# Order of gate, up and down products on TensorE in a seven-product FFN

**Trace summary.** The page is one execution under the profiler, slowest core; times in us unless marked ns, Lnnn a source line. Parts: engine busy times, 40 slices in busy tenths (PEclk is TensorE's granted clock), DMA queues, the critical chain, the costliest instruction groups (busy, mean ns, idle before and its releaser), DMA issues. The chain is left out here.

```text
span 3189.5 us, 45350 instructions
## 1 busy us (share of the span) xinstructions
PE 3041.1 (95%) x14318; PEld 2477.7 (78%) x14318; DVE 2117.2 (66%) x2759; ACT 1240.5 (39%) x2151; POOL 2277.8 (71%) x1954
## 2 busy tenths in 40 slices
PE   6999999998989999999999999999999989999999
PEld 6777776777977888888776767777776778888887
DVE  6485665777874445445545667887874777778787
ACT  4322766134631001001243447767763333333333
POOL 3584766673398888888642358888887668788788
PEclk9999999999999999999999999999999999999999
DMA  6367321557631111111122451111113311121113
GB/s 240 108 198 201 91 59 65 210 160 273 220 105 47 59 53 46 59 53 46 59 89 82 138 164 42 40 48 45 37 37 129 119 57 47 56 62 55 44 59 135
DMA packets 141260, 306.15 MB, mean 96 GB/s; under 512 B 37152, under 2 KB 70176, under 8 KB 141024
## 3 DMA queue, kind: packets, MB, share of 16 engines
q1 hardware_dynamic: 127968, 261.28, 26.2%
q10 hardware_dynamic: 13184, 43.52, 4.4%
HBM read 255.87 MB, written 48.82 MB: 96 GB/s over the span
## 5 line engine op out<-in xcount | busy, mean ns | idle before, releaser
L1593 POOL TENSOR_TENSOR a_pl<-a_p,a_ph 128x512 fp32r<-128x512 f32 x320 | 454.9, 1447 | 84.0 <-ACT a_p L1538 84.0
L164 PE MATMUL ps<-a_q,a_k 97*128 97x512 f32 x960 | 270.2, 394 | 0.7 <-POOL a_v L1605 0.7
L1537 ACT ACTIVATE a_ph<-ps 128x512 fp32r<-128x512 f32 x320 | 192.7, 602 | 168.5 <-PE ps L164 167.9
L1969 POOL TENSOR_TENSOR wlo<-raw,whi 128x512 fp32r<-128x512 f32 x140 | 203.1, 1466 | 74.1 <-ACT whi L2438 68.6
L1436 DVE TENSOR_REDUCE a_top<-ps 128x1 f32<-128x512 f32 x256 | 171.9, 686 | 90.5 <-PE ps L1353 88.8
L164 PE MATMUL ps<-mixed_hi,l_whi 128*128 128x512 f32 (+1 forms) x544 | 206.8, 380 | 10.8 <-POOL l_wlo L139 4.8
L3329 POOL TENSOR_TENSOR l_wlo<-l_raw,l_whi 128x512 fp32r<-128x512 f32 x154 | 200.3, 1300 | 12.8
L164 PEld LDWEIGHTS ps<-a_q,a_k 97*128 97x128 f32 x960 | 177.8, 189 | 38.6 <-POOL a_v L1605 1.6
L164 PE MATMUL ps<-mixed_lo,l_whi 128*128 128x512 f32 (+1 forms) x544 | 205.5, 378 | 0.0
L164 PE MATMUL ps<-mixed_hi,l_wlo 128*128 128x512 f32 (+1 forms) x544 | 205.3, 377 | 0.0
L4132 DVE SCALAR_TENSOR_TENSOR residual<-ps,mod,residual 128x512 f32<-128x512 f32 x176 | 132.0, 750 | 108.7 <-PE ps L164 108.6
(11 more groups left out here) (453 smaller groups left out, 9258.2 us busy)
## 6 DMA issues: line engine op xcount, KB each, us to landing
l_raw<-in_w_ffn SPq DMA_DIRECT2D x132, 512.0 KB, 3.8
raw<-in_w_ffn SPq DMA_DIRECT2D x46, 512.0 KB, 3.6
l_row<-in_mod_t ACTq DMA_DIRECT2D x32, 512.0 KB, 4.4
f_vraw<-in_mod_t ACTq DMA_DIRECT2D x24, 512.0 KB, 4.1
a_k<-scratch_k SPq DMA_DIRECT2D x32, 320.0 KB, 6.9
f_raw<-in_w_in SPq DMA_DIRECT2D x16, 512.0 KB, 5.2
l_raw<-in_w_out SPq DMA_DIRECT2D x16, 512.0 KB, 4.3
l_shared_row<-in_mod_t ACTq DMA_DIRECT2D x16, 512.0 KB, 5.7
```

The lines of the kernel that those rows point to most:

```text
L164: last = nc.tensor.matmul(out, a, b, start=at == 0, stop=at == n - 1)
L1537: nc.scalar.activation(ph[:, kk % 2, c], b, ACT.Exp).then_inc(s["exp"], 1)
L1593: nc.gpsimd.tensor_tensor(pl[:, kk % 2, c], p[:, kk % 2, c], ph[:, kk % 2, c].bitcast(F32), ALU.subtract).then_inc(s["pl"], 1)
L1969: nc.gpsimd.tensor_tensor(wl[:, slot(x), :], raw_half(SOURCE[x]), wh[:, slot(x), :].bitcast(F32), ALU.subtract)\
```

**Starting point.**

| what | value |
|---|---|
| median of three runs | 3192.05 us |
| profiled execution's own time | 3191.29 us |
| its span | 3189.5 us |
| granted TensorE clock, mean | 0.989 |
| PE busy over the span | 3041.1 us (95%) |
| POOL (GpSimd) busy | 2277.8 us (71%) |
| DVE (VectorE) busy | 2117.2 us (66%) |
| ACT (ScalarE) busy | 1240.5 us (39%) |
| stretch 2860 to 2918 us, about one iteration of the loop: PE / DVE / ACT / POOL busy | 57.79 / 44.97 / 19.27 / 47.48 us |
| the same stretch: granted clock | 1.00 |

**Computes.**

```python
def swiglu(a, wg, wu, wd):
    return (jax.nn.silu(a @ wg) * (a @ wu)) @ wd
...
# the last layer: 1024 latent tokens, D_MODEL = 1024, FFN_HIDDEN = 2816, float32
f_lat = modulate(rmsnorm(h, norm_ffn_g[layer]), sh2[:, None], sc2[:, None])
h = h + g2[:, None] * swiglu(f_lat, ffn_w_gate[layer], ffn_w_up[layer], ffn_w_down[layer])
```

**Patch.** TensorE's order in the loop changes; the other engines' programs stay as they are.

```diff
                     with each(pe, LAST) as i:
-                        for x in range(PRODUCTS):
+                        for x in range(0, PRODUCTS, 2):
                             product(i, x)
-                            down_products(i, x // 2, x % 2)
+                            product(i, x + 1)
+                            down_products(i, x // 2, 0)
+                            down_products(i, x // 2, 1)
```

**Estimate beforehand.** The prediction took TensorE to bound layer 1's FFN loop; a stall at product 9 longer by 1.3 us in each of ten iterations gave 3192 + 13 = 3205 us, range 3196 to 3212.

**Outcome.** Slower: a run takes 0.51% more time than it did.

| | before | after |
|---|---|---|
| median of five runs | 3192.05 us | 3207.81 us |
| lowest to highest | 3189.38 to 3198.22 us | 3205.80 to 3213.01 us |
| span of the profiled execution | 3189.5 us | 3204.0 us |
| first product of the loop to the end of the span | 608.83 us | 624.95 us |
| one iteration of the loop | 57.71 us | 58.96 us |

The kernel became slower: ratio 1.0051, 95% interval 1.0037 to 1.0066, 15.8 us by the medians. The fourth row is worked out from the traces (3189.5 - 2580.67 and 3204.0 - 2579.05) and leaves out what lies ahead of the loop, which the change doesn't touch and which differs by some us from run to run; by it the loss is 16.1 us.

The account below looks back on a forecast made before the run.

Parts of the forecast that it names:

- The limit: In layer 1's FFN loop TensorE is the limit, busy 57.79 of 58.00 us an iteration; only small waits winnable.
- The stall at product 9: Product 9, wanted at 2907.76, ready at 2909.44, stalls TensorE about 1.7 us instead of 0.37, 1.3 us more each iteration.
- Product 11: In the loop, product 11 follows product 9 by a margin of about 0.2 us, so a little more may come.
- The sum: Ten loop iterations give 10 x 1.3 = 13 us more; 3192 + 13 = 3205 us.
- The way to the other side: ScalarE's and GpSimd's chain runs ahead, the loop's present waits vanish: 4 us less, 3188 us; chance of faster 0.05.

**Why the prediction was right in direction and size, and where it missed.**

The cause of the measured 15.8 us (ratio 1.0051) is one longer stall of TensorE in each of the ten iterations of the FFN loop, at product 9, whose weight comes late, and a later end of the last iteration. In the profiled executions the loop lost 11.4 us and the end 4.7 us. The forecast was 3205 us (3196 to 3212); 3207.81 us were measured.

**The limit.** The prediction read TensorE as the limit of the loop, with only the small wait at product 9 to win. That holds: 252 matmuls take 57.2 us at their pace, the iteration before took 57.71 us, and the shortest in any kernel here was 57.20 us.

**The stall at product 9.** The prediction said that product 9 would be wanted 1.36 us earlier, that its low weight half hangs on a three-engine chain starting at the end of down product 2, which comes no earlier, and that the stall would grow from 0.37 to 1.7 us. Measured: 1.59 us in each of ten iterations, the iteration 1.25 us longer (57.71 to 58.96), against 1.3 forecast. The chain is shown and not only read off: with nothing changed but the order of two ScalarE instructions, so that the copy of weight 8 no longer stands behind the operand copy that waits for down product 2, the changed kernel took 3191.84 us and its iteration 57.23 us. The same swap in the kernel before won 0.5 us an iteration, as much as that kernel's own stall costs: 0.37 us until product 9 starts, and 0.13 us by which its 12 matmuls then run longer than 2.72 us. And the new order in the pair of products 8 and 9 alone, one pair of seven, already gave 59.06 us an iteration and 3205.25 us.

In the Trainium skill, "Perfetto Trace Analysis", section "Optimization Strategy", a gap that repeats on the engine that should be saturated can mean too few buffers for the next tile, and one is told to make what it waits for start sooner. The second fits here and the first doesn't: the gap went (1.59 us to none) with the same three weight slots, by the order of one queue.

**Product 11.** The prediction gave it about 0.2 us of margin and said that a little more may come from it; the trace before shows 0.33 us (low half ready at 2917.45, product at 2917.78). In the changed kernel it didn't wait, since the stall at 9 delays it as well. With the pair of 8 and 9 put back it did: the wait moved there (0.90 us idle, iteration 58.80 us, 3206.70 us). Only with both pairs put back was the loop as fast as before, 57.61 us an iteration, and the kernel took 3193.97 us (ratio 1.0000). So the fault isn't product 9's own: it is a run of GpSimd's work from product 8's weight to product 11's that begins at the end of down product 2, and either odd product in it is late when wanted 1.36 us sooner. Swapping the other five pairs costs nothing in the loop.

**The sum.** "Ten iterations give 10 x 1.3 = 13 us" had 1.6 us too much for the loop (11.4 us), and no term for the tail, which was 4.7 us. The first is small: an iteration did lose 1.25 us, but two of the ten had another wait before the change, for a down product's weight, which cost about 0.65 us each, and none after. The second is the step that failed: the sum ended with the loop, and the change acts once more in the last iteration. That the two errors have opposite signs is luck, and by it the sum came nearer to the measured time than its terms were. In the last iteration VectorE's fixed order reads down product 5's first half before the adds of product 11; the new order puts that half behind product 11, and the read came 12.32 us behind product 9 in place of 7.87, 4.45 us later, of which the added half down product makes 1.36 and its place behind product 11 the other 3.1. From there VectorE has no slack up to the end of the kernel, so this is passed on. With the last iteration alone in the old order the read came at 7.86 us and the stretch from product 9 to the end took 49.13 us, against 55.29 us with the change and 49.20 us before. Down product 5 is not alone in this: with products 8 to 11 in the old order and only the other pairs in the new one, it was read at 7.89 us, but VectorE then waited 1.76 us for down product 6, and from product 9 to the end it was 53.23 us.

The other 1.6 us of the tail, 42.97 against 41.33 us from that read to the end, is longer work, and it took up besides the 1.50 us in which VectorE had waited there before. VectorE's subtraction for down operand 6 took 1.68 us where it took 0.69 us, and its last one 1.82 us where it took 0.68, while its adds out of PSUM kept 0.68 us. Both before and after the change the subtraction for down operand 6 falls together with GpSimd's work. Before, it began at 3149.40, just ahead of this GpSimd subtraction, which took 1.76 us where the one in front of it took 1.30:

```profile
3149.47 1.76 POOL L1969 TENSOR_TENSOR wlo<-raw,whi 128x512 fp32r<-128x512 f32 x1
```

After, it began at 3162.26, behind the start of this GpSimd sum, which kept its 1.30 us, and ended at 3163.94:

```profile
3162.10 1.30 POOL L2058 TENSOR_TENSOR residual<-residual 128x512 f32<-128x512 f32 x1
```

The Trainium skill, "SBUF — State Buffer", section "SBUF: two separate sides", has VectorE instructions with two SBUF inputs and GpSimd's instructions exclude each other on a shared pair of ports for a whole instruction, and the one that starts first gets it. These rows agree with it, 1.76 us for the GpSimd instruction in the one case and 1.68 us for VectorE's in the other, though no run here took the overlap away by itself.

**The way to the other side.** The prediction's counter-case, that looser down products and later reads would let ScalarE's and GpSimd's chain start ahead and remove the wait (3188 us), didn't come about: the looser order gave this chain nothing, as its first link waits for the end of a pair, which both orders share. VectorE's later reads gave it nothing and cost the loop nothing either. VectorE waited 108.9 us for down products in the kernel that reached 57.23 us an iteration, and 16.5 us in the one that took 59.06.

**What to carry to other kernels.**

When an order on the limiting engine is changed, list for each product when it is wanted and when its operands are ready, and find what the readiness hangs on: a chain whose first link doesn't move turns every us of earlier demand beyond its margin into a stall, in each iteration. Putting back the one place where the wait shows may only move it to the next place of the same run of work; look for the run's start instead, which here was an instruction that stood in its queue behind another's wait. Follow the order once more through the last iteration, where an engine that had slack in the loop may have none.

**What the runs showed of the hardware.**

The same GpSimd subtraction of 128x512 took 1466 ns in the mean before the change and 1368 ns after (`wlo<-raw,whi`), and GpSimd's busy time of an iteration fell from 47.02 to 45.19 us with the same 33 instructions. So it is durations that changed, this one by 0.1 us in the mean; that they hang on how GpSimd's work falls against VectorE's fits the rows of the last iteration above and is not shown by a run of its own. Ahead of the loop, where all kernels are the same, the loop's first product stood between 2576.32 and 2585.57 us in the profiled executions, a spread as large as the effect of some of these edits; counting from that product removes it.
